# Reordering the first block of a two-block transformer kernel, and four smaller edits

### Which function is being tuned?

```
hn = rmsnorm(h); proj = hn @ w_in            # 9240 columns: fq fk fv ff gq gk gv ga gb gz gate_fox gate_gdn
y_fox = forgetting attention(fq, fk, fv)      # 8 heads of 128, causal, plus cumulated log sigmoid(ff)
q, k, v = silu(causal conv of 4 taps(gq, gk, gv)); q, k = l2norm
o = gated delta rule(q, k, v, g(ga), beta(gb)) # 8 heads, a triangular system per head
y_gdn = rmsnorm(o) * silu(gz)
h += (sigmoid(gate_fox) * (y_fox @ w_f) + sigmoid(gate_gdn) * (y_gdn @ w_g)) @ w_out
h += (silu(u_gate) * u_val) @ w_down          # u = conv of 3 taps(rmsnorm(h) @ w_up), 2 x 2816 wide
h = rmsnorm(h)
for layer in range(4):                        # second block: mixers A, B, C, A, 16 heads of 64
    h += mixer(rmsnorm(h))                    # A: top-64 indexed keys, B: window 128, C: latent with rope
    h += square(relu(rmsnorm(h) @ w_up)) @ w_down   # 4096 wide
```

### What does the change do?

Five edits. (1) **First block**: x is loaded in two halves around chunk 0, the small constants after the second block, and the first splits are made chunk by chunk. The blocks now stand as gq gq gz gk gk gz narrow gv gv. The taps of the convolution are single steps (`conv_tap`) between chunk splits, the squares and sums of a half feature follow it at once (`silu_square`, `norm_sums`, 64 columns a matmul where it was one), the last half feature's taps and beta v's transposes stand inside the levels, and the squares at the delta rule's end alternate with splits. (2) **Level zero and one**: the masked B of level zero has four buffers (`first_b`), transposes and products alternate, and POOL masks one attention group in each of the levels 1 to 4. (3) **Attention cores**: a pair is divided by two `tensor_tensor` with a broadcast operand, the scores alternate between four banks, and the low part is written one pair later; the gate blocks no longer wait for earlier readers. (4) **First block's feed-forward**: the last hidden slice is transposed after the first chunk of the down projection before it. (5) **Wide up projection** in slices 2 to 7 of each second-block layer: one matmul over high and low activations side by side (512 columns, now one tensor `t_hT`) and one of 256 columns; the low products land in their own half bank, so ACT copies them out and DVE adds before relu and square. The lists of DVE and PE also repeat a wait on a value already reached, 16 and 4 times.

```diff
-        hTh = sb("hTh", [P, KD, S], F32R)
-        hTl = sb("hTl", [P, KD, S], F32R)
+        hT = sb("hT", [P, KD, 2, S], F32R)
+        hTh = hT[:, :, 0, :]
+        hTl = hT[:, :, 1, :]
...
+        w_in_block = lambda c0: add_block(column_block(w_in_v, KD, c0, COLS))
+        blk_gq = two_blocks(w_in_v, gq0)
+        blk_gz = [w_in_block(gz0)]
+        blk_gk = two_blocks(w_in_v, gq0 + D)
...
-        blk_gz = two_blocks(w_in_v, gz0)
+        blk_gv = two_blocks(w_in_v, gq0 + 2 * D)
+        blk_gqkv = blk_gq + blk_gk + blk_gv
...
+        def score_bank(h):
+            return acc(2 + h % 2, 3 * P) if h // 2 % 2 == 0 else up(h % 2, 3 * P)
...
-        kdec = slot(CV, 1024).rearrange("p (h s) -> p h s", s=P)
+        kdec = slot(MISC, 1024, 1024).rearrange("p (h s) -> p h s", s=P)
...
+        Bm_more = slot(VP, 1024, 1024).rearrange("p (b n) -> p b n", b=2)
+
+        def first_b(g):
+            return (Bm if g < 2 else Bm_more)[:, g % 2, :]
...
+            for g0 in (0, 2):
+                for g in (g0, g0 + 1):
+                    upto(pe, "aa_done", g + 1)
+                    for i in range(4):
+                        t, h = uh(4 * g + i)
+                        last = M(acc(g, P, i * P), tk_(ck, h, t), tk_(cq, h, t), start=True, stop=True)
+                    last.then_inc(sem("qk_done"), 1)
+                for g in (g0, g0 + 1):
+                    upto(pe, "b_done", g + 1)
+                    if g < 2:
+                        upto(pe, "kc_done", g + 1)
+                    else:
+                        pe.wait_ge(fm_done, 5)
+                    transposes([((up if g < 2 else tpb)(g % 2)[:, i * P:(i + 1) * P], first_b(g)[:, i * P:(i + 1) * P])
+                                for i in range(4)], sem("bt_done"))
 
...
+                if level == 1:
+                    upto(pe, "t_upd", 4)
+                    feature_transpose(5)
+                if level == 4:
+                    pe.wait_ge(silu_done, 6)
+                if level in (4, 5):
+                    beta_v_rows(2 * (level - 4))
+                    beta_v_rows(2 * (level - 4) + 1)
...
-            sp.dma_start(Xv, x[0].rearrange("(t p) d -> p t d", p=P)).then_inc(sem("x_in"), 16)
+            rows_x = x[0].rearrange("(t p) d -> p t d", p=P)
+
+            def load_x(cb):
+                cols = slice(cb * COLS, (cb + 1) * COLS)
+                sp.dma_start(X[:, :, cols], rows_x[:, :, cols]).then_inc(sem("x_right_in" if cb else "x_in"), 16)
+
+            load_x(0)
...
+                        if c == 0:
+                            load_x(1)
+                    if first and item[1] > 0:
                         first = False
...
+                def corrections():
+                    for bank_pair, cols in ((UP, slice(0, COLS)), (TP, slice(COLS, 2 * COLS))):
+                        last = A_(hid[:, cols].rearrange("p (m s) -> p m s", s=S),
+                                  bank_pair[:, :].rearrange("p (m s) -> p m s", s=COLS)[:, :, S:2 * S], ACT.Copy)
+                    last.then_inc(relu_done, 1)
...
-            ahead(0)
+            highs(0, 0, 1)
             upto(act, "gains_done", 1)
             high_half(t_in1, 0)
-
-            def feature_block(m):
+            highs(0, 1, 4)
+            high_half(t_in1, 1)
+            sum_squares(t_in1)
...
+            for c in range(4):
+                for u in range(4 * c, 4 * c + 4):
+                    last = A_(unit(DT)[:, u % 2, :], unit(DA)[:, u, :], ACT.Square, accum_out=oss[:, u:u + 1])
+                    if u < 15:
+                        link(last)
+                if c == 3:
+                    last.then_inc(sem("oss_done"), 1)
+                highs(blk_fqk[1], c, c + 1)
...
-                    if idx >= 2:
-                        if idx - 2 < 4:
-                            upto(pool, "t_upd", idx - 1)
-                        else:
-                            upto(pool, "iu_done", idx - 5)
-                    pool.tensor_tensor(Bm[:, g % 2, :].rearrange("p (u s) -> p u s", s=P),
+                    if idx >= 6:
+                        upto(pool, "iu_done", idx - 5)
+                    elif idx >= 4:
+                        upto(pool, "t_upd", idx - 3)
...
-                if level == 0:
-                    for g in range(4):
-                        upto(pool, "at_done", g + 1)
-                        v = unit(DT)[:, 4 * g:4 * g + 4, :]
-                        pool.tensor_tensor(v, v, tri[:, :].unsqueeze(1).broadcast_to([P, 4, P]), ALU.mult)\
-                            .then_inc(sem("am_done"), 1)
+                if 1 <= level < 5:
+                    g = level - 1
+                    upto(pool, "at_done", g + 1)
+                    v = unit(DT)[:, 4 * g:4 * g + 4, :]
+                    pool.tensor_tensor(v, v, tri[:, :].unsqueeze(1).broadcast_to([P, 4, P]), ALU.mult)\
...
+            def normalise_pair(h):
+                link(V.reciprocal(esum_v[:, :, h:h + 2], esum_v[:, :, h:h + 2]))
+                for t in range(NT):
+                    both = lg_t[:, h % 6:h % 6 + 2, LT[t]]
+                    last = V.tensor_tensor(both, both, esum_v[:, t, h:h + 2].unsqueeze(2).broadcast_to([P, 2, (t + 1) * P]),
+                                           ALU.mult)
+                return last
...
+                def output_low(p):
+                    dve.wait_ge(oh_done, pb + p + 1)
+                    V.tensor_tensor(hTl[:, p, :], acc(p % 2, S), hTh[:, p, :].bitcast(F32),
+                                    ALU.subtract).then_inc(ol_done, 1)
...
+                    if not nxt:
+                        rest(c0 + 8 * (n - 1) + 4)
...
+                def sum_relu_squared(j):
+                    dve.wait_ge(relu_done, j + (b - it_n[0] + 1))
+                    for bank_pair, cols in ((UP, slice(0, COLS)), (TP, slice(COLS, 2 * COLS))):
+                        v = hid[:, cols].rearrange("p (m s) -> p m s", s=S)
+                        last = V.tensor_tensor(v, bank_pair[:, :].rearrange("p (m s) -> p m s", s=COLS)[:, :, 0:S],
+                                               v, ALU.add)
+                    last.then_inc(sum_done, 1)
+                    dve.wait_ge(sum_done, j + (b - it_n[0] - 2 * f + 1))
+                    V.scalar_tensor_tensor(hid[:, :], hid[:, :], 0.0, hid[:, :], ALU.max, ALU.mult)\
+                        .then_inc(hid_done, 1)
...
+            rests(blk_gz[0], 0, 2)
+            conv_tap(0, 3)
+            rests(blk_gz[0], 2, 3)
+            conv_tap(0, 2)
+            rests(blk_gz[0], 3, 4)
+            conv_tap(0, 1)
+            rests(blk_gk[0], 0, 1)
+            conv_tap(0, 0)
+            rests(blk_gk[0], 1, 2)
+            conv_tap(1, 3)
+            rests(blk_gk[0], 2, 3)
+            conv_tap(1, 2)
+            rests(blk_gk[0], 3, 4)
+            conv_tap(1, 1)
...
+            def use_wide(c, it, k0):
+
+                pe.wait_ge(split_done, it * 8 + (c + 1 - 8))
+                w_hi = wh[:, c % SPL, :].rearrange("p (k n) -> p k n", n=COLS)
+                w_lo = wl[:, c % SPL, :].rearrange("p (k n) -> p k n", n=COLS)
+                for k in range(2):
+                    both = hT[:, k0 + k, :, :].rearrange("p c s -> p (c s)")
+                    for m in range(4):
+                        cols = slice(m * P, (m + 1) * P)
+                        out_ = (up if m < 2 else tpb)(m % 2)
+                        M(out_, w_hi[:, k, cols], both, start=k0 + k == 0, stop=False)
+                        ins = M(out_[:, 0:S], w_lo[:, k, cols], hTh[:, k0 + k, :], start=False,
+                                stop=k0 + k == KD - 1)
+                ins.then_inc(spl_free, 1)
...
+                        if k == 0 and early is not None:
+                            transpose_hidden(early)
...
+                up_mm(c0 + 4 + 8 * (n - 2), None)
+                pe.wait_ge(ul_done, b + n - 1)
+                dn_mm(c0 + 8 + 8 * (n - 2), None, False, False, early=n - 1)
...
-                    up_mm(c0 + 4, j, UP)
+                    for k in range(4):
+                        use_wide(c0 + 4 + k, j, 2 * k)
...
+            block_mm(blk_gq[0])
+            upto(pe, "taps_in", 16 * 4)
+            transposes([(acc(2, 96), stage2[0:96, :])] +
+                       [(acc(3, 44, 44 * i), stage3[0:44, i, :]) for i in range(3)], sem("taps_ps"))
+            block_mm(blk_gq[1], within=lambda: feature_transpose(0))
+            block_mm(blk_gz[0], within=lambda: feature_transpose(1))
...
+            block_mm(blk_gk[0], within=lambda: norm_sums(0))
+            block_mm(blk_gk[1], within=lambda: feature_transpose(2))
+            norm_sums(1)
+            block_mm(blk_gz[1], within=lambda: feature_transpose(3))
             block_mm(blk_small)
-            feature_transpose(5)
-            for it in blk_gz:
-                block_mm(it)
-            delta_rule_pe(pe, M, transposes)
+            norm_sums(2)
+            block_mm(blk_gv[0])
+            norm_sums(3)
```

(9 more changed lines are left out.)

527 lines of the change are left out of this document (311 added, 216 removed).

### What does the profiler show before the change?

The page is one execution under the profiler, slowest core; times in us unless marked ns, Lnnn a source line. Parts: engine busy times, 40 slices in busy tenths (PEclk is TensorE's granted clock), DMA queues, the critical chain, the costliest instruction groups (busy, mean ns, idle before and its releaser), DMA issues.

```text
span 1972.4 us, 27959 instructions
## 1 busy us (share of the span) xinstructions
PE 1771.8 (90%) x10124; PEld 1531.3 (78%) x10124; DVE 1142.7 (58%) x1926; ACT 919.3 (47%) x1470; POOL 195.4 (10%) x281
## 2 busy tenths in 40 slices
PE   6988889999999978699998799994699999769999
PEld 5777887787788866499986599983479998649997
DVE  4754435446677765765556665554455556576554
ACT  4352143454554443554445554455554445255443
POOL 3002531010000001300001400001000000130000
PEclk9987999999999986799998999997799999689999
DMA  7440006535555452056664156553046566105562
GB/s 233 128 132 7 1 1 183 173 114 183 170 177 184 157 171 94 1 175 188 190 184 158 33 182 186 186 161 108 1 150 190 183 191 177 64 18 182 185 189 87
DMA packets 157903, 270.27 MB, mean 137 GB/s; under 512 B 15148, under 2 KB 41211, under 8 KB 157819
## 3 DMA queue, kind: packets, MB, share of 16 engines
q1 hardware_dynamic: 156299, 263.35, 43.0%
q0 software_dynamic: 1504, 5.79, 0.9%
q10 hardware_dynamic: 16, 0.00, 0.0%
HBM read 268.04 MB, written 1.07 MB: 136 GB/s over the span
## 4 chain that ended last, share of the span: by engine, by line
PE 79%; DVE 10%; ACT 6%; POOL 2%; issue 2%; DMA 0%; SPq 0%; DVEq 0%; ACTq 0%; POOLq 0%
PE p_AC L2050 11%; PE p_AC L2052 11%; PE p_AC L2051 10%; PE p_UP L2050 6%; PE p_UP L2052 6%; PE p_UP L2051 6%; PE p_UP L2070 5%; PE p_UP L2069 5%; PE p_UP L2068 5%; PE p_TP L2100 3%; ACT t_lg L1291 2%; DVE t_wl L1666 2%; PE p_UP L982 1%; PE p_AC L994 1%; POOL t_sm L1625 1%
## 5 line engine op out<-in xcount | busy, mean ns | idle before, releaser
L1666 DVE TENSOR_TENSOR t_wl<-t_raw,t_wh 128x1024 fp32r<-128x1024 f32 (+2 forms) x524 | 608.1, 1170 | 556.6 <-ACT t_wh L1193 554.4
L1193 ACT ACTIVATE t_wh<-t_raw 128x1024 fp32r<-128x1024 f32 (+2 forms) x524 | 527.0, 1015 | 599.5 <-PE p_AC L2052 254.2
L2050 PE MATMUL p_AC<-t_wh,t_uTh 128*128 128x512 f32 x612 | 242.3, 396 | 20.9 <-DVE t_wl L1666 17.9
L2070 PE MATMUL p_UP<-t_hTh,t_wl 128*128 128x256 f32 x896 | 253.6, 283 | 0.0
L2069 PE MATMUL p_UP<-t_hTl,t_wh 128*128 128x256 f32 x896 | 253.6, 283 | 0.0
L2068 PE MATMUL p_UP<-t_hTh,t_wh 128*128 128x256 f32 x896 | 253.4, 283 | 0.0
L2050 PE MATMUL p_UP<-t_wh,t_hTh 128*128 128x512 f32 (+3 forms) x576 | 229.0, 398 | 25.1 <-DVE t_wl L1666 15.7
L2051 PE MATMUL p_AC<-t_wl,t_uTh 128*128 128x512 f32 x612 | 241.1, 394 | 0.0
L2052 PE MATMUL p_AC<-t_wh,t_uTl 128*128 128x512 f32 x612 | 241.0, 394 | 0.0
L2052 PE MATMUL p_UP<-t_wh,t_hTl 128*128 128x512 f32 (+3 forms) x576 | 225.4, 391 | 0.0
L2051 PE MATMUL p_UP<-t_wl,t_hTh 128*128 128x512 f32 (+3 forms) x576 | 225.3, 391 | 0.0
(11 more groups left out here) (314 smaller groups left out, 2462.7 us busy)
## 6 DMA issues: line engine op xcount, KB each, us to landing
t_raw<-in_w_up SPq DMA_DIRECT2D x128, 512.0 KB, 3.7
t_raw<-in_w_down SPq DMA_DIRECT2D x128, 512.0 KB, 3.8
t_raw<-in_w_in SPq DMA_DIRECT2D x72, 512.0 KB, 3.8
t_raw<-in_w_up SPq DMA_DIRECT2D x88, 256.0 KB, 4.2
t_raw<-in_a_w_in SPq DMA_DIRECT2D x26, 512.0 KB, 3.7
t_raw<-in_w_down SPq DMA_DIRECT2D x44, 256.0 KB, 3.2
t_raw<-in_a_w_out SPq DMA_DIRECT2D x16, 512.0 KB, 3.4
t_raw<-in_b_w_in SPq DMA_DIRECT2D x12, 512.0 KB, 3.6
```

The lines of the kernel that those rows point to most:

```text
L1193: A_(wh[:, c % SPL, 0:size(c)], raw[:, c % RAW, 0:size(c)], ACT.Copy).then_inc(high_done, 1)
L1666: V.tensor_tensor(wl[:, c % SPL, 0:n], raw[:, c % RAW, 0:n], wh[:, c % SPL, 0:n].bitcast(F32), ALU.subtract).then_inc(split_done, 1)
L2050: M(outs[t], a_hi, w_hi[:, k, :], start=first and k == 0, stop=False)
L2070: ins = M(out_, w_lo[:, k, cols], a_hi, start=False, stop=k0 + k == KD - 1 and m % 2 == 1)
```

### How long did it take before?

| what | value |
|---|---|
| median of three runs | 1968.5 us (1967.12, 1968.5, 1975.12) |
| the profiled execution | 1974.12 us, of which the span 1972.4 us |
| mean granted TensorE clock | 0.932 |
| PE, DVE, ACT, POOL busy | 90%, 58%, 47%, 10% of the span |
| chain that ended last | PE 79%, DVE 10%, ACT 6%, POOL 2%, issue 2% |

### What was expected?

PE, busy 90% of the span, was taken as the bound, with slack in the first block's idling and low clock. Terms summed to −92.4 from the profiled 1974.12: 1881.7 by the profile, 1876 by the median; range 1852 to 1912.

### Did it help?

New time over old: 0.9561, so faster.

The changed kernel takes 1883.38 us (median of four runs, 1881.88 to 1883.7), against 1968.01 us for the kernel before in the same comparison: 84.6 us less. The ratio, taken over all the runs and not from the two medians, is 0.9561, interval 0.9538 to 0.9584. The forecast was 1876, its range 1852 to 1912. Later runs gave 1882.23 for the changed kernel and 1972.41 for the one before, 90.2 us less (ratio 0.9552, interval 0.9537 to 0.9567). The kernel before spread from 1965.9 to 1975.1 in these later comparisons, the changed one from 1881.6 to 1884.3.

What follows compares the result with a forecast made beforehand.

Steps and rivals of the forecast that it cites:

- (a): Start of the kernel: x in two halves brings the first product at about 9.3 instead of 15.19 us, −5.9 us.
- (b): First block's eight blocks and delta rule: of 60.5 us lost to idling and low clock, 16 remain, −44.5 us.
- R1: Rival: the clock stays low in the first block, so (b) gives only −18.5; 1902 us, chance 20%.
- (c): After the delta rule: PE's low-part wait goes, −5.8, and the gate blocks' waits before the forgetting attention, −5.0 us.
- Forgetting attention: Its 4 pairs gain from the attention pair edits, −1.5 us, counted apart from the −14 of (e).
- (d): End of first feed-forward: earlier transposition leaves 4.3 of PE's 8.73 us low-part wait, −5.5 us with the clock.
- (e): Attention pairs in layers 0 to 3: two-product division, later low part and more score banks shorten pairs, −14 us.
- (f): Wide up projection, slices 2 to 7 of four layers: 768 places save 13.3 ns each, −10.2 us.
- the sign of 21.5: Wide loop: a slice of 21.5 us, not 21.1, would show that the matmul's fixed cost isn't there.
- R5: Rival: the wide loop's hidden-slice chain outlasts the down projection in 24 slices; slower, about 1984 us, chance 3%.
- R2: Rival: mingled lists starve PE, one long wait becoming four in nine blocks; 1912 us, chance 9% with R6.
- R4: Rival: better than forecast, front at its floor and (e) at 24; about 1858 us, chance 6%.

Runs made afterwards that it cites:

- undo_three: Changed kernel with POOL's attention masks right behind level zero, gate blocks' evacuation waits and the last hidden slice's late transposition restored: 1900.61 us, +18.4 against 1882.2.
- undo_taps: Changed kernel with the taps of the first four half features again as one run of sixteen instructions behind a block's four splits: 1889.38 us, +6.0.

### Why was the prediction right, and where it wasn't?

Point by point, with the two traces of before as bounds.

- *(a) Start*, −5.9: −4.8 to −5.2. The first product starts at 10.02, not 9.3. ACT's first split starts at 6.70, .7 later than I put the arrival.
- *(b) Eight blocks and delta rule*, −44.5: −33.3 to −38.7, inside the bounds and short of the value. I left 16 of 60.5 lost, 11 idle and 5 by the clock. The trace has 10.2 idle (117.31 − 114.43 and 110.96 − 103.62) and 6.8 from 13.7 us at 1.2 GHz: 17.0, so this part was well sized. The mis-sized term is the work. I counted 206.5; 228.27 less 17.0 is 211.3, and the two traces of before give 210.2 and 210.6 in the same way (PE's busy time less half of it where the clock is low). So only 51 to 57 us were lost before, not 60.5. I also put idle at 17% of the delta rule under R1, where the earlier trace rows give 13%. The clock, which R1 kept low, rose as the forecast had it. What I hadn't seen is that the last low stretch comes from the narrow block, not from a pause. Of the delta rule's 25 to 29 us, the masks of POOL are 8.7; the rest (steps moved out, four B buffers, the other order) wasn't tried piece by piece, and neither was the order of the blocks.
- *(c) After the delta rule*, −10.8: −12.3 to −14.0. The gate blocks' waits alone are 7.1, since 3.4 us of low clock went with 5.1 of idling. There I had counted the waits and none of the clock.
- *Forgetting attention*, −1.5: −1.5 to −1.6. But undo_three loses 1.7 here by the waits ahead of it, through 3.4 us at 1.2 GHz, so the saving wasn't that of the division.
- *(d) First feed-forward*, −5.5: −3.8 to −5.6. PE's wait fell by 4.9, near the 4.4 of the forecast; the stretch itself moves by 3.8 us between traces of the same code.
- *(e) Attention*, −14: −20.8 to −22.0. The mechanism that I priced first, the division, is worth at most 3 us; its saving on DVE is real (.6 and .15 us a pair) and mostly off the path. The later low part, which I gave at most the .41 of PE's wait, is worth 16 us: it ends a mutual wait of ACT and DVE. I read PE's wait and not what ACT and DVE waited for. The rule of the Trainium skill's page "SBUF — State Buffer", "Who interferes with whom", that a `tensor_tensor` with both inputs in SBUF contends with GpSimd's reads, agrees with this trace: with POOL working the product went from .684 to .942 us, as the row of 1112 beside 682 had shown. My conclusion from it does not. The `tensor_scalar` slowed too, so DVE's saving was largest where POOL works. I also wrote that the short instructions are not at twice a rate. Without POOL, in core 2, 128 more columns add 64 ns to a `tensor_scalar` (284 to 348) and 129 to a product (426 to 684 for 256 more): that is twice the rate, behind a fixed part of some 220 and 168 ns.
- *(f) Wide form*, −10.2: −5.8 by the undone edit, −5.0 to −7.3 by the table, −4.6 by the 24 slices. A mis-sized term: I took .227 for the wide matmul from one whose neighbours are as wide, and it is .236, so 7.3 ns a place were saved and not 13.3. The slice of "21.6" was also wrongly worked out: 96 × .120 and 48 × .227 are 22.4, and that is what the trace of before shows. The "21.1" and the sign of 21.5 hang on it; by the forecast's own terms they are 22.0 and 22.4. The hidden chain stayed hidden, as forecast; R5 has nothing for it.
- *From profile to median.* By the profile the sum was −92.4, and the spans differ by 92.4 from the first trace and by 83.6 from the second; by medians it is −84.6 and, in the later runs, −90.2. That the sum met the first trace is luck: (b) and (f) were too large by 9 to 16, (e) and (c) too small by 8 to 11. The step that made 1876 out of 1881.7 did not hold. I took 5.6 off on both sides, as if profiled executions were always that much above the median. The 5.6 was the distance of one execution from the median of three runs, of a kernel whose time varies by 9 us: the 27 later runs have their median at 1973.1, near that execution. The changed kernel's profiled execution (1881.88) was below its own median.

R1 and R2 didn't come: there are no short DVE waits in every block, and the clocks are 0.94 and 1.00. What undo_taps shows (+6.0) is the opposite of R2: the steps mingled one by one cost PE less than the runs of sixteen. R4's 1858 does not follow from its terms: (b) at −60 and (e) at −24 give 1850.

### What carries over to other kernels?

Where two engines take turns in a loop, price a move by what each of the two waits for, not by the busy time it saves: a 0.42 us instruction one step later was worth 16 us, and halving the instructions of a division at most 3. A short wait of PE costs more than its length where the clock falls behind it, so removing it gives back both; and a block of narrow matmuls can be the cover of another engine's work, which has to be moved first. Before a profile's time is turned into a median, take the profile of the kernel before twice, and more than three of its runs.
